# The shared expert as the first 16 blocks of the expert stage, with the expert tables built in that stage and a final stage that reads one tensor

### What is the reference?

```python
x = layer_norm(ALPHA * x + (1.0 + g1) * mix, ln1_g, ln1_b)
u = x * (1.0 + sc2) + sh2                      # (2048, 1024)
scores = sigmoid(u @ w_router)                 # 64 experts, the best 8 by groups, weights to 2.5
for block in blocks_of_128_rows_by_expert:     # rows gathered by expert, padded to 128
    gate, up = split(u[tok] @ w13[e])          # 1024 -> 2 x 256
    acc[tok] += ((silu(gate) * up) @ w2[e]) * wt
sg, su = split(u @ ws13)                       # the shared expert, 1024 -> 2 x 256
ffn = acc + (silu(sg) * su) @ ws2
x = layer_norm(ALPHA * x + (1.0 + g2) * ffn, ln2_g, ln2_b)
```

### Which lines change?

The shared expert leaves the mixer, and its weights are no longer loaded there. It becomes the first 16 blocks of the expert stage: rows loaded in order with no index, the weights split once into high and low parts, the same three products, output scaled by 1. The stage that built the tables is merged into the expert stage: TensorE and VectorE build the tables ahead of the first block, and the lists of rows are read and transposed during the shared blocks. The tensor x1 is gone: ScalarE writes ALPHA times the residual, and that is what y_acc begins as. The block outputs are multiplied by (1 + g2) before they are added, by VectorE alone, both halves. The final stage then loads y_acc alone, holds all 16 tiles at once, and normalises in two VectorE operations; ScalarE computes the square root, and GpSimd has no part.

```diff
-            sp.dma_start(ws13, t["ws13"].rearrange("(p c) n -> p c n", c=DC)).then_inc(SL.sem, 16)
-            sp.dma_start(ws2, t["ws2"].rearrange("(p c) n -> p c n", c=2)).then_inc(SL.sem, 16)
...
-                need(sp, DV, ("x1", tt))
-                sp.dma_start(X1[bass.ds(it * TB + tt * P, P), :], x1[tt % 2]).then_inc((X0, X1S)[tt % 2].sem, (X0, X1S)[tt % 2].mark(tt, 16))
...
@@ -718,8 +708,6 @@
                     out_products(tt + 1, 1, range(DC), first=True, last=True)
                 else:
                     rank(tt - 1)
-                if tt:
-                    need(pe, AC, ("ysh", tt - 1))
                 need(pe, DV, ("u2", tt))
                 v = u2.rearrange("p (n c) -> p n c", c=DC)
                 for k in range(DC):
@@ -732,22 +720,6 @@
                 for k in range(DC):
                     mm = pe.matmul(bank[4][:, 0:NE], u2t[:, k, :], wrt[:, k, :], start=(k == 0), stop=(k == DC - 1))
                 mark(mm, ("score", tt))
-                if tt == 0:
-                    pe.wait_ge(SL.sem, 32)
-                for k in range(DC):
-                    mm = pe.matmul(bank[5][:, :], u2t[:, k, :], ws13[:, k, :], start=(k == 0), stop=(k == DC - 1))
-                mark(mm, ("sh", tt))
-                need(pe, DV, ("hs", tt))
-                v = hs.rearrange("p (n c) -> p n c", c=2)
-                for k in range(2):
-                    mm = pe.transpose(bank[6][:, k * P:(k + 1) * P], v[:, :, k], ident[:, :])
-                mark(mm, ("hst", tt))
-                need(pe, AC, ("hst", tt))
-                for n in range(2):
-                    for k in range(2):
-                        mm = pe.matmul(bank[2 + n][:, :], hst[:, k * P:(k + 1) * P], ws2[:, k, n * 512:(n + 1) * 512],
-                                       start=(k == 0), stop=(k == 1))
-                mark(mm, ("ysh", tt))
             rank(NCH - 1)
...
                 do(act.activation(rt[:, 0:NE], bank[4][:, 0:NE], ACT.Sigmoid), ("score", tt), wait=False)
                 if tt + 1 < NCH:
                     std(tt + 1)
-                need(act, PE, ("sh", tt))
-                do(act.activation(hs, bank[5][:, 0:256], ACT.Silu), ("silu", tt), wait=False)
-                need(act, PE, ("hst", tt))
-                do(act.activation(hst, bank[6][:, 0:256], ACT.Copy), ("hst", tt), wait=False)
-                need(act, PE, ("ysh", tt))
+                need(act, DV, ("x1", tt))
                 if tt:
                     need(act, SS, tt - 1)
-                for n in range(2):
-                    do(act.activation(ysh[:, n * 512:(n + 1) * 512], bank[2 + n][:, :], ACT.Copy), ("ysh", tt), wait=False)
+                do(act.activation(ysh, x1[tt % 2], ACT.Copy, scale=ALPHA), ("ysh", tt), wait=False)
...
                 x = x1[tt % 2]
                 need(dve, R0 if tt % 2 == 0 else R1, tt)
                 if tt >= 2:
-                    need(dve, (X0, X1S)[tt % 2], tt - 2)
+                    need(dve, AC, ("ysh", tt - 2))
...
                 if tt + 1 < NCH:
                     residual(tt + 1)
                     normalise(tt + 1)
-                need(dve, AC, ("silu", tt))
-                do(dve.tensor_tensor(hs, hs, bank[5][:, 256:512], ALU.mult), ("hs", tt), wait=False)
...
+    NSH = NTB * NCH
+    FIRST_SPLIT = 9
...
+            sp.dma_start(raw13[:, 0, :], t["ws13"].rearrange("(p c) n -> p (c n)", c=DC)).then_inc(w13_loaded[0], 16)
+            sp.dma_start(raw2[:, 0, :], t["ws2"].rearrange("(p c) n -> p (c n)", c=2)).then_inc(w2_loaded[0], 16)
+            need(sp, DV, "turn_e")
             turns = sp.value_load(used[0:1, 1:2], min_val=1, max_val=NE)
...
-            for q in range(2):
-                load2(load13(q, q), q)
...
+            load2(load13(0, 1), 1)
+            with sp.Fori(1, NE // 2 + 1) as i:
+                with sp.If(turns > i * 2 - 1):
                     for q in range(2):
                         sp.wait_ge(w13_low, i * 2 + q - 1)
-                        e = load13(i * 2 + q, q)
+                        e = load13(i * 2 + q - 1, q)
                         sp.wait_ge(w2_low, i * 2 + q - 1)
                         load2(e, q)
...
+            def up(b, q, j):
+                if isinstance(j, int) and j < 0:
+                    turn, par = 1, 0
+                else:
+                    turn = pe.value_load(tab[0:1, bass.ds(j, 1), NEED], min_val=2, max_val=NE + 1)
+                    par = pe.snap((turn + 1) % 2)
                 pe.wait_ge(w13_low, turn)
                 pe.wait_ge(xt_low, b * 2 + 2)
...
+            def step(b, q, j, turned):
+                up(b, q, j)
+                pe.wait_ge(x_gathered[q], turned)
+                pe.wait_ge(xt_low, b * 2 + 4)
+                turn_x(q)
+                down(b - 1, 1 - q, j - 1)
...
+                    need(pe, DV, "lists_out")
+                turn_h(b, q)
+            up(0, 0, -NSH)
             pe.wait_ge(x_gathered[0], 32)
             pe.wait_ge(xt_low, 4)
             turn_x(0)
             turn_h(0, 0)
+            need(pe, DV, "tab")
+            for b in range(1, NSH + 1):
+                step(b, b % 2, b - NSH, 16 * ((b + 2) // 2 + 1))
+            n = pe.value_load(used[0:1, 0:1], min_val=1, max_val=NBLK)
             with pe.Fori(0, NPAIR) as i:
                 with pe.If(n > i * 2):
                     for s in range(2):
-                        b, q = i * 2 + s + 1, 1 - s
-                        up(b, q)
-                        pe.wait_ge(x_gathered[q], i * 16 + 32 + 16 * s)
-                        pe.wait_ge(xt_low, b * 2 + 4)
-                        turn_x(q)
-                        down(b - 1, s)
-                        turn_h(b, q)
+                        step(i * 2 + s + 1 + NSH, 1 - s, i * 2 + s + 1, i * 16 + 32 + 16 * s + 8 * NSH)
...
+            def next_turn(b, j, when, loaded, done, split, *pieces):
+                if isinstance(j, int) and j < 0:
+                    if b in (FIRST_SPLIT, FIRST_SPLIT + 1) and when == b - FIRST_SPLIT + SPLIT_A:
+                        act.wait_ge(loaded[1], 16)
+                        split(1, *pieces)
+                    return
...
+            def step(b, q, j):
+                act.wait_ge(h_turned, b)
+                act.activation(ht_p[1 - q][0][:, :], bank[HB[1 - q]][:, 0:DE], ACT.Copy).then_inc(ht_high, 1)
+                next_turn(b, j, SPLIT_A, w13_loaded, h_ready, split13, HALVES[0])
+                gate(b, q)
+                next_turn(b, j, SPLIT_B, w13_loaded, h_ready, split13, HALVES[1])
+                copy_x(b + 2, q)
+                next_turn(b - 1, j - 1, SPLIT_B, w2_loaded, y_ready, split2)
+            need(act, DV, "tab")
+            for b in range(1, NSH + 1):
+                step(b, b % 2, b - NSH)
...
+            def step(b, q, j):
+                dve.wait_ge(ht_high, b)
+                dve.tensor_tensor(ht_p[1 - q][1][:, :], bank[HB[1 - q]][:, 0:DE], ht_p[1 - q][0][:, :].bitcast(F32),
+                                  ALU.subtract).then_inc(ht_low, 1)
+                next_turn(b, j, SPLIT_A, split13, HALVES[0])
+                times_up(b, q)
+                next_turn(b, j, SPLIT_B, split13, HALVES[1])
+                copy_x(b + 2, q)
+                dve.wait_ge(y_ready, b + 1)
+                dve.wait_ge(yo_free, b)
+                for half, freed in ((0, yo_left), (1, yo_right)):
+                    c = slice(512 * half, 512 * half + 512)
+                    scale = 1.0 if isinstance(b, int) else list_w[:, bass.ds(j - 1, 1)]
+                    dve.scalar_tensor_tensor(out=yo[1 - q][:, c], in0=bank[5 + half][:, :], scalar=scale,
+                                             in1=g2p1[:, c], op0=ALU.mult, op1=ALU.mult).then_inc(freed, 1)
+                next_turn(b - 1, j - 1, SPLIT_B, split2)
...
+                    dve.wait_ge(lists_read, 32)
+                    for g, (o, w) in enumerate(GROUPS):
+                        do(dve.tensor_copy(tok_f[0:w, g, :], by_block[0:w, g, :, 0]), "tok_f")
...
+                    need(dve, PE, "lists")
+                    do(dve.tensor_copy(list_tok[:, 0:NTAB], bank[HB[1 - q]][:, 0:NTAB]), wait=False)
+                    do(dve.tensor_copy(list_w[:, :], bank[HB[1 - q]][:, 256:256 + NTAB]), "lists_out")
+            for b in range(1, NSH + 1):
+                step(b, b % 2, b - NSH)
...
+            def lists():
+                need(pool, DV, "lidx")
+                pool.wait_ge(lists_written, 16 * TOPK * (NTB * NCH + 1))
...
+            def load_rows(b):
+                pool.dma_start(xg[b % 2][:, :], U2[b * P:(b + 1) * P, :]).then_inc(x_gathered[b % 2], 16)
...
-            for b in range(5):
-                places(gidx[b % 2], b)
-                if b >= 2:
-                    pool.wait_ge(x_turned, 2 * b - 2)
-                    pool.wait_ge(x_gathered[b % 2], 16 * (b // 2))
-                gather(b % 2)
+            for b in range(2):
+                load_rows(b)
+            lists()
+            for b in range(2, 5):
```

(203 more changed lines are left out.)

194 lines of the change are left out of this document (50 added, 144 removed).

### What does the profiler show before the change?

The page is one execution under the profiler, slowest core; times in us unless marked ns, Lnnn a source line. Parts: engine busy times, 40 slices in busy tenths (PEclk is TensorE's granted clock), DMA queues, the critical chain, the costliest instruction groups (busy, mean ns, idle before and its releaser), DMA issues. The chain is left out here.

```text
span 3595.1 us, 60708 instructions
## 1 busy us (share of the span) xinstructions
PE 3108.1 (86%) x17084; PEld 2149.7 (60%) x17085; DVE 1966.0 (55%) x3151; ACT 1178.6 (33%) x1893; POOL 1028.7 (29%) x1309
## 2 busy tenths in 40 slices
PE   7798888988798888988779999998989999999930
PEld 3346543474345643464368877887777778887820
DVE  1067652866448562765545455555555555556447
ACT  0022221222122221222234454445554444445412
POOL 2001020010201011020324444343444444444447
PEclk9998999989999999999989999999999999999965
DMA  8510212003120212103178787778877777787645
GB/s 287 193 70 1 106 59 77 35 2 129 59 81 8 89 59 77 53 2 129 41 242 235 196 239 231 220 224 260 246 237 243 213 229 227 208 238 241 159 149 194
DMA packets 113214, 538.45 MB, mean 150 GB/s; under 512 B 15636, under 2 KB 15764, under 8 KB 91850
## 3 DMA queue, kind: packets, MB, share of 16 engines
q1 hardware_dynamic: 58444, 357.08, 27.2%
q0 software_dynamic: 51248, 170.76, 20.0%
q10 hardware_dynamic: 3408, 9.00, 0.7%
HBM read 417.10 MB, written 119.69 MB: 149 GB/s over the span
## 5 line engine op out<-in xcount | busy, mean ns | idle before, releaser
L482 PE MATMUL bank<-arena 128*128 128x512 f32 x1344 | 589.2, 600 | 49.3 <-DVE arena L914 49.3
L1486 PE MATMUL bank<-w_high,xt_high 128*128 x1288 | 520.5, 404 | 54.4 <-DVE w_low L1604 47.2
L1486 PE MATMUL bank<-w_high,xt_low 128*128 x1288 | 506.3, 393 | 0.0
L1486 PE MATMUL bank<-w_low,xt_high 128*128 x1288 | 503.0, 391 | 0.0
L482 PEld LDWEIGHTS bank<-arena 128*128 128x128 f32 x1344 | 257.7, 193 | 377.6 <-issue 322.9
L1604 DVE TENSOR_TENSOR w_low<-raw,w_high (+1 forms) x256 | 302.0, 1221 | 157.4 <-ACT w_high L1535 156.4
L1695 POOL DMA_INDIRECT y_acc<-yo,sidx x160 | 292.5, 1828 | 71.5 <-POOL sidx L1693 67.8
L1486 PEld LDWEIGHTS bank<-w_high,xt_high 128*128 128x128 f32 x1288 | 244.0, 189 | 108.4 <-issue 63.2
L1535 ACT ACTIVATE w_high<-raw (+1 forms) x256 | 256.8, 1051 | 127.1 <-issue 89.4
L1486 PEld LDWEIGHTS bank<-w_high,xt_low 128*128 128x128 f32 x1288 | 242.7, 188 | 53.8
L1486 PEld LDWEIGHTS bank<-w_low,xt_high 128*128 128x128 f32 x1288 | 243.7, 189 | 46.7
(11 more groups left out here) (407 smaller groups left out, 5019.5 us busy)
## 6 DMA issues: line engine op xcount, KB each, us to landing
raw<-in_w SPq DMA_DIRECT2D x64, 2048.0 KB, 8.8
raw<-in_w SPq DMA_DIRECT2D x64, 1024.0 KB, 5.3
arena<-in_w_in SPq DMA_DIRECT2D x29, 1536.0 KB, 6.0
arena<-in_w_mod SPq DMA_DIRECT2D x12, 2048.0 KB, 8.8
arena<-in_xt SPq DMA_DIRECT2D x5, 2048.0 KB, 17.2
factors<-in_ws SPq DMA_DIRECT2D x4, 2048.0 KB, 8.8
arena<-in_x SPq DMA_DIRECT2D x16, 512.0 KB, 8.7
x_rows<-tmp SPq DMA_DIRECT2D x16, 512.0 KB, 3.5
```

The lines of the kernel that those rows point to most:

```text
L482: mm = pe.matmul(bank[n % 4][:, :], wb[g % 2][:, c, (n % GRP) * P:(n % GRP + 1) * P], ut[:, c, :], start=(c == 0), stop=(c == DC - 1))
L1486: mm = pe.matmul(bank[2 + q][:, :], xt_p[q][xp][:, k, :], w13p[wp][:, bass.ds(par * DC + k, 1), :].rearrange("p a n -> p (a n)"), start=(k ...
```

### How long did it take before?

| | us |
|---|---|
| time, median of 3 runs | 3605.14 (3592.66 to 3610.49) |
| time of the profiled execution | 3596.89 |
| span in its profile | 3595.1 |
| TensorE busy | 3108.1 (86%) |
| VectorE busy | 1966.0 (55%) |
| ScalarE busy | 1178.6 (33%) |
| GpSimd busy | 1028.7 (29%) |

### What was predicted before the run?

Limits: TensorE at mixer block ends (then VectorE's routing chain nearly as long) and in the expert stage, GpSimd's passes in the final stage. Sum -110 + 155 - 20 - 46 - 5 = -26 us: 3579 us, 8 in 10 between 3540 and 3615.

### What happened to the run time?

About level: a run takes 0.31% less time than it did.

With the change the kernel takes 3590.74 us (median of 20 runs, 3579.38 to 3605.55) against 3602.6 us before (median of 20 runs, 3587.6 to 3618.96): ratio 0.9969, 95% interval 0.9956 to 0.9982, about 12 us faster. The profiled execution has a span of 3587.5 us, against 3595.1 us before.

What follows compares the result with a forecast made beforehand.

Steps and rivals of the forecast that it cites:

- how much of the mixer's freed time comes off: End of the mixer's four token blocks: of about 172 us of TensorE products, 28 us less per block, 110 in all.
- The 16 blocks: Expert stage, TensorE busy 9.7 us a block: the 16 new shared-expert blocks add 155 us.
- The tables: Start of expert stage: first blocks need neither lists nor an expert's number, so TensorE begins about 20 us earlier.
- The final stage: GpSimd's two passes go, VectorE takes 4.5 us a tile, 72 us; about 46 us fall away.
- ScalarE's relief: Output scaling: VectorE takes over ScalarE's half, 0.7 us a block, and ScalarE is freed; about even, 5 us gained.
- VectorE's taking over both halves of the output: Expert stage, way to slower: VectorE delivers late, each block grows 0.3 us, about 3630 us; slower 0.18.

### Why the gain was less than half of the forecast

The forecast was 3579 us, 26 us faster; measured was a ratio of 0.9969 (0.9956 to 0.9982), 12 us faster, within half a per cent of before. The time lies in the forecast range, and the gain is less than half of the one named.

**Main cause of the outcome.** The change moves the shared expert to where it costs more. Where it stood, at the end of each of the mixer's four blocks, TensorE spent about 172 us on its products, but without them TensorE spends much of that time waiting for VectorE (34 us idle instead of 16 in the last four tiles of the fourth block): taking the shared expert out of the old kernel and putting it nowhere ended the mixer 88.7 us earlier and made the kernel 75.5 us faster. In the expert stage TensorE is the limit, and the 16 blocks cost their full 150 us (149.95 us busy of 150). An estimate from these readings makes that move alone a loss of some 61 to 75 us; no run holds it alone. It is paid for by the two other parts: the first blocks, which need neither the lists of rows nor an expert's number (-18.5 us), and the final stage, with one tensor to load and no GpSimd (-53.8 us, which no run takes apart). What is left is 7.5 us in the traces and 12 us in the times.

**The step that failed: how much of the mixer's freed time comes off.** The forecast took 28 us a block, 110 us in all, on the argument that VectorE's chain would be nearly as long as TensorE's remaining work. Measured were 87.7 us; the four tiles at the end of a block fell from 117.9 to 98.4 us on average, 19.5 us, and the rest came ahead of them. The direction was right, and so was it that not all of the 172 us would come off; the size was not, by 22 us. The forecast set VectorE's chain beside TensorE's remaining work and counted the rank product as a wait within VectorE's chain, but the two engines do not run side by side there. The rank product, the small product that gives each row its place among the rows of its expert, needs VectorE's choice of experts and stands on TensorE between the two halves of the next tile's output projection. So choice, rank product, second half, residual and LayerNorm follow one another, 24.3 us a tile. Before the change TensorE had other products to do until the choice was ready, and its wait there was 0.0 us; with the change it is 97.2 us. With the rank product moved behind both halves the mixer ended 29.9 us earlier and the kernel took 3555.9 us, ratio 0.9895 (0.9874 to 0.9916): that is the 22 us by which the mixer missed the forecast, and more.

**Two waits that the estimate left out.** VectorE waits 2.0 us in a tile for a square root that stands behind a sigmoid and two table loads on ScalarE. It waited as long in the old kernel (26.1 us over all tiles), where TensorE never waited for the choice. With the square root taken ahead of the sigmoid in the changed kernel, this wait fell from 26.0 to 6.9 us and the mixer ended 15.1 us earlier. With the rank product moved it fell to 13.3 us without that, so the two gains do not simply add. In the trace each of the table loads takes 1.28 us, and the square root starts 0.01 us after its own. The Trainium skill, "ScalarE: Activation LUTs", section "What ACT_TABLE_LOAD costs", names about 1283 ns for the load, which this trace shows too, and a further drain of about 1380 ns for every switch, which does not stand between load and activation here; the trace decides. The other is what TensorE's own wait leaves behind: after 4.5 us of idle time the granted clock was 0.51 for 3.5 us, which is the lower of its two levels, 1.2 GHz, and four products took 3.63 instead of 1.88 us. With products that nothing reads in those waits the clock in the tiles rose from 0.80 to 0.92 and a middle tile fell from 24.3 to 22.6 us; that is some 12 us over four blocks, but the mixer ended only 5.8 us earlier, as stretches outside these tiles were longer in that trace.

**The other terms.** The 16 blocks were put at 155 us and took 150. The tables were put at 20 us and gave 18.5. The final stage was put at 46 us and gave 53.8: a tile takes 4.1 us, not 4.5. The 5 us that ScalarE's relief was to give did not show: the other 160 blocks took 1623.0 us against 1620.5. So the misses partly cancel, the mixer's 22 us and these 5 on one side, the shared blocks' 5 and the final stage's 8 on the other, and that the time lies in the range owes something to that. VectorE's taking over both halves of the output was named as the way to a slower kernel, with 0.3 us more in every block. It added 99 us to VectorE's work in those blocks (980.62 against 881.94 us) and nothing to their time that stands out of the spread of that stage, 10.1 us each as before; VectorE is idle for more than a third of it.

### What carries over to other kernels?

Before work is moved off a busy engine, look at what the other engine does meanwhile: the work is worth what remains of it when the other engine's chain has been laid beside it, and it costs its full length where it is put if that engine never waits there. When a freed engine begins to wait, follow the wait round: a product in the middle of a sequence that needs another engine's result can close a loop, and to move it a few instructions later gave more here (30 us at the end of the mixer) than the whole change (12 us). A wait that was as long before the change can lie on the path after it, so list the waits of the chain that becomes the limit, not only its work.

### What did the runs show of the hardware that was not expected?

GpSimd and VectorE slowed each other in the old final stage, and their busy times hide it, as a pass that waits counts as busy. In the old kernel VectorE's passes over 128x1024 took, beside GpSimd's two passes, on average (groups by line, kernel before):

```profile
L1809 DVE SCALAR_TENSOR_TENSOR xa<-xa,yy 128x1024 f32<-128x1024 f32 x16 | 37.8, 2361 | 0.5
L1808 DVE TENSOR_TENSOR yy<-yy,g2p 128x1024 f32<-128x1024 f32 x16 | 27.6, 1726 | 37.4 <-DMA yy<-y_acc 37.0 <-issue 0.4
```

and with GpSimd out of the stage such a pass took 1234 and 1286 ns. The mean of 2361 ns hides two kinds, as the timeline of the kernel before shows:

```profile
3479.99 3.20 POOL L1790 TENSOR_TENSOR xa<-yy,ln2b 128x1024 f32<-128x1024 f32 x1
3481.03 3.25 DVE L1809 SCALAR_TENSOR_TENSOR xa<-xa,yy 128x1024 f32<-128x1024 f32 x1
...
3487.77 1.23 DVE L1809 SCALAR_TENSOR_TENSOR xa<-xa,yy 128x1024 f32<-128x1024 f32 x1
3487.91 3.29 POOL L1788 TENSOR_TENSOR yy<-xa,ln2g 128x1024 f32<-128x1024 f32 x1 [4.72 <-ACT xa L1779]
```

Of the 16 such passes, the 7 that started while GpSimd was idle took 1.22 to 1.23 us, and the 9 that started during a pass of GpSimd took 3.24 to 3.25 us and ended about 1.1 us after that pass. GpSimd's own passes took 2.33 us at the shortest and 3.29 us when VectorE had just started ahead of them, as above. The Trainium skill, "SBUF — State Buffer", section "SBUF: two separate sides", says that an operation of VectorE with two inputs in SBUF and one of GpSimd that reads SBUF lock a common pair of ports against each other for a whole instruction; the 3.25 us beside 1.23 us agree with that. What this cost the old final stage as a whole is not shown, as no run took GpSimd out of it by itself.

The granted clock in the mixer's last tiles did not by itself decide their time: 90.2 us at 0.79 with the rank product moved, 95.3 us at 0.92 with the waits filled, 98.3 us at 0.80 with neither.
